# First two units of three projections taken chunk by chunk, their norm's sum moved to the third unit, and an early request for the tanh table

### Which function is being tuned?

```python
def rmsnorm(x, g):
    return x * lax.rsqrt(jnp.mean(x * x, axis=-1, keepdims=True) + RMS_EPS) * g

def rglru_mixer(a, conv_buf, h0, w_in, w_conv, b_conv, w_ga, b_ga, w_gx, b_gx, lam, w_out):
    gate, xb = jnp.split(a @ w_in, 2, axis=-1)
    xc, new_buf = causal_dwconv(xb, conv_buf, w_conv, b_conv)
    r = jax.nn.sigmoid(block_diag(xc, w_ga) + b_ga)
    ig = jax.nn.sigmoid(block_diag(xc, w_gx) + b_gx)
    ...
    y = (jax.nn.gelu(gate) * hs) @ w_out

def conv_ffn(a, buf, w_up, w_conv, b_conv, w_down):
    gate, val = jnp.split(a @ w_up, 2, axis=-1)
    gate_c, new_buf = causal_dwconv(gate, buf, w_conv, b_conv)
    return (jax.nn.gelu(gate_c) * val) @ w_down, new_buf

# each layer
h = h + mixer(rmsnorm(h, norm_mix[i]))
h = h + conv_ffn(rmsnorm(h, norm_ffn[i]), ...)
```

### What does the change do?

A new function `first_pair` issues the matmuls of the first three units of both up projections and of the recurrent projection. It takes chunks 0 to 5 of the first unit, then chunks 0 to 5 of the second, and then chunks 6 and 7 of both. The third unit follows, and the norm's sum goes after its fifth matmul (before: after the first unit's 24). The set of matmuls is the same. ScalarE asks for the tanh table at step 4 of the recurrent stage, ahead of its wait for that step's eviction.

```diff
@@ ScalarE, recurrent stage
                 if i < DC:
                     hi(u + EARLY + 4)
+                if i == 4:
+                    nc.scalar.preload_act_table(ACT.Tanh)
                 if i < DC:
                     act.wait_ge(acc_read, before(u) + 1)
@@ TensorE
+            def first_pair(u, k):
+
+                for c in range(DC - 2):
+                    a_ready(k)(c)
+                    chunk(u, c, aH, aL)
+                for c in range(DC - 2):
+                    chunk(u + 1, c, aH, aL)
+                for c in (DC - 2, DC - 1):
+                    a_ready(k)(c)
+                    chunk(u, c, aH, aL)
+                    chunk(u + 1, c, aH, aL)
+                unit(u + 2, aH, aL, between=lambda i: norm_sum(k) if i == 3 else None)
@@ def ffn(layer)
-                for u in range(u0, u0 + 2 * FC):
-                    unit(u, aH, aL, ready=a_ready(k) if u == u0 else None)
-                    if u == u0:
-                        norm_sum(k)
+                first_pair(u0, k)
+                for u in range(u0 + 3, u0 + 2 * FC):
+                    unit(u, aH, aL)
@@ recurrent projection
-            for i in range(2 * DC):
-                unit(U_XB + i, aH, aL, ready=a_ready(2) if i == 0 else None)
-                if i == 0:
-                    norm_sum(2)
+            first_pair(U_XB, 2)
+            for i in range(3, 2 * DC):
+                unit(U_XB + i, aH, aL)
                 if 3 <= i < DC + 3:
```

### What did one profiled run look like?

The page is one execution under the profiler, slowest core; times in us unless marked ns, Lnnn a source line. Parts: engine busy times, 40 slices in busy tenths (PEclk is TensorE's granted clock), DMA queues, the critical chain, the costliest instruction groups (busy, mean ns, idle before and its releaser), DMA issues.

```text
span 632.7 us, 12818 instructions
## 1 busy us (share of the span) xinstructions
PE 596.3 (94%) x5074; PEld 512.8 (81%) x5074; DVE 459.4 (73%) x844; ACT 364.3 (58%) x617; POOL 239.8 (38%) x259
## 2 busy tenths in 40 slices
PE   7999885898999999999999989998999999999996
PEld 6878664796888888888888768886888888888885
DVE  4688679656588788878678786788877777785432
ACT  6784253657576666556565668546655556663322
POOL 3212225561325554444000299833344455520000
PEclk9999976998999999999999989999999999999998
DMA  9782696234867676668998853025666666778501
GB/s 265 210 216 67 171 275 221 69 94 131 285 181 216 197 199 198 195 200 241 269 262 229 218 166 101 2 70 163 194 190 197 191 197 199 224 216 237 165 7 68
DMA packets 205636, 113.84 MB, mean 180 GB/s; under 512 B 5585, under 2 KB 202305, under 8 KB 205553
## 3 DMA queue, kind: packets, MB, share of 16 engines
q1 hardware_dynamic: 203385, 106.89, 60.1%
q0 software_dynamic: 1680, 5.79, 2.6%
q10 hardware_dynamic: 512, 0.35, 0.2%
HBM read 109.36 MB, written 3.90 MB: 179 GB/s over the span
## 4 chain that ended last, share of the span: by engine, by line
PE 68%; DVE 15%; ACT 5%; DMA 5%; issue 4%; POOL 2%; DVEq 0%; SPq 0%; ACTq 0%; POOLq 0%
PE acc L1405 19%; PE acc L1408 19%; PE acc L1411 19%; DVE w_lo L922 5%; ACT w_hi L582 2%; DMA stage<-in_w_ffn_down 2%; DMA stage<-in_w_attn_in 2%; PE acc L1536 1%; PE acc L1538 1%; PE acc L1537 1%; PE misc L1723 1%; DVE aL L931 1%; DMA area<-in_x_prompt 1%; PE acc L1385 1%; DVE area L1052 1%
## 5 line engine op out<-in xcount | busy, mean ns | idle before, releaser
L1405 PE MATMUL acc<-aH,w_hi 128*128 128x264 f16 (+1 forms) x904 | 251.8, 279 | 2.3 <-DVE aL L931 2.0
L1408 PE MATMUL acc<-aL,w_hi 128*128 128x264 f16 (+1 forms) x904 | 251.6, 278 | 0.0
L1411 PE MATMUL acc<-aH,w_lo 128*128 128x264 f16 (+1 forms) x904 | 251.5, 278 | 0.0
L922 DVE SCALAR_TENSOR_TENSOR w_lo<-stage,w_hi 128x1024 f16<-128x1024 f32 (+1 forms) x155 | 204.1, 1321 | 47.6 <-ACT w_hi L582 47.5
L582 ACT ACTIVATE w_hi<-stage 128x1024 f16<-128x1024 f32 (+1 forms) x155 | 171.5, 1109 | 46.3 <-PE acc L1411 27.5
L1405 PE MATMUL acc<-zH,w_hi 128*128 128x264 f16 x384 | 106.0, 276 | 0.0
L1408 PE MATMUL acc<-zL,w_hi 128*128 128x264 f16 x384 | 106.0, 276 | 0.0
L1411 PE MATMUL acc<-zH,w_lo 128*128 128x264 f16 x384 | 106.0, 276 | 0.0
L1405 PEld LDWEIGHTS acc<-aH,w_hi 128*128 128x128 f16 (+1 forms) x904 | 89.5, 99 | 17.8 <-DVE aL L931 2.5
L1408 PEld LDWEIGHTS acc<-aL,w_hi 128*128 128x128 f16 (+1 forms) x904 | 90.7, 100 | 14.7 <-issue 0.6
L1411 PEld LDWEIGHTS acc<-aH,w_lo 128*128 128x128 f16 (+1 forms) x904 | 90.6, 100 | 13.7
(11 more groups left out here) (401 smaller groups left out, 971.8 us busy)
## 6 DMA issues: line engine op xcount, KB each, us to landing
stage<-in_w_ffn_up SPq DMA_DIRECT2D x88, 512.0 KB, 4.5
stage<-in_w_ffn_down SPq DMA_DIRECT2D x32, 704.0 KB, 5.7
stage<-in_w_attn_in SPq DMA_DIRECT2D x26, 512.0 KB, 5.6
stage<-in_w_rec_in SPq DMA_DIRECT2D x16, 512.0 KB, 4.9
stage<-in_w_attn_out SPq DMA_DIRECT2D x8, 512.0 KB, 3.8
stage<-in_w_rec_out SPq DMA_DIRECT2D x8, 512.0 KB, 3.9
area<-in_x_prompt SPq DMA_DIRECT2D x2, 512.0 KB, 4.8
out_new_k_prompt<-area SPq DMA_DIRECT2D x2, 512.0 KB, 9.4
```

The source lines that it names most:

```text
L922: v.scalar_tensor_tensor(low, stage[:, place_in_line(u) % 4, 0:n, 0:cols], WSCALE, high, ALU.mult, ALU.subtract).then_inc(lo_done, 1)
L1405: t_.matmul(out, high[:, c, :], xH[:, x0 + c, :], start=first and c == 0, stop=False)
L1408: t_.matmul(out, high[:, c, :], xL[:, x0 + c, :], start=False, stop=False)
L1411: ins = t_.matmul(out, low[:, c, :], xH[:, x0 + c, :], start=False, stop=last and c == n - 1)
```

### What were the times without the change?

| | before |
|---|---|
| median of 3 runs | 634.88 us |
| the profiled execution | 634.54 us, span 632.7 us |
| TensorE busy | 596.3 us (94%) |
| VectorE busy | 459.4 us (73%) |
| ScalarE busy | 364.3 us (58%) |
| GpSimd busy | 239.8 us (38%) |
| mean granted clock of TensorE | 0.975 |
| share of the chain that ended last | PE 68%, DVE 15%, ACT 5%, DMA 5% |

### What was expected?

TensorE, busy 94% of the span, was taken to bound the kernel. The terms 3.3 + 0.8 - 0.5 - 0.8 gave +2.8 us on 634.88, so 637.5 us was predicted, range 632 to 642.

### What happened to the run time?

The edit cost 0.64% of the run time.

The changed kernel took 639.12 us (median of 14 runs, 636.64 to 641.17) against 635.20 us before (14 runs, 631.49 to 637.74). The ratio is 1.0064 with a 95% interval of 1.0044 to 1.0083, which is +4.1 us (2.8 to 5.3) of 635.2: slower, by less than 1%. The mean granted clock of TensorE is 0.981 in the changed kernel's trace and 0.975 in the one before, so a lower mean clock is not what made it slower.

The account below looks back on a forecast made before the run.

Parts of the forecast that it names:

- After the waits for `aL` and tanh the granted clock falls, each fall costs 1.7 us, and the waits can be won: Whole span: waits of 2.5 us for aL and 2.1 us for tanh; clock falls to 0.50 and 0.61, roughly 1.7 us each.
- In the first up projection there is no wait for the activations to win: First up projection: no aL wait to win; TensorE already waits 0.3 us on a bank freed by the value eviction.
- The sum moves by 29 matmuls of 0.113 us, 3.3 us, and the chain behind it is one of latencies: First up projection: norm's sum moves from behind 24 matmuls to behind 53; fifth and sixth units start late, about 3.3 us lost.
- Plus 0.8 us for a fall of the clock: First up projection: a likely fall of the clock costs perhaps 0.8 us on top of the 3.3 us.
- The recurrent projection gains 0.5 us, one fall of the clock exchanged for another: Recurrent projection: reciprocal about 1.9 us later, first gate matmul waits some 2 us, nearly eating the won waits; about -0.5 us.
- The second up projection gains 0.8 us: Second up projection: about 2 us of waits and one clock fall go, new waits about 1.2 us at two units; about -0.8 us.
- The sum: Whole kernel: the terms 3.3 + 0.8 - 0.5 - 0.8 add up to +2.8 us on 634.88.
- The way to the other side: Fifth units have more slack, first up projection loses nothing, other two win waits and both clock falls: some 6 us, 629 us.

### Why was the prediction right, and where its terms were off?

Stages are measured here between three small transposes on TensorE that every kernel has: just ahead of the first up projection, behind its units (the first stage), and just ahead of the second up projection (the recurrent stage); the third stage is the rest of the span.

The main cause: the kernel is slower because in the first up projection the norm's sum runs behind 53 matmuls where it ran behind 24. That alone, with the units in their old order, made the kernel 3.1 us slower (ratio 1.0049, 1.0029 to 1.0070) and lengthened the first stage from 135.51 to 139.03 us; the full change makes it 139.04. Taking the first two units chunk by chunk with the sum in its old place cost nothing (135.51 us, ratio 0.9997, 0.9970 to 1.0023). With the first up projection put back and all else changed, the kernel was level with the one before (ratio 0.9994, 0.9969 to 1.0019).

The waits of the kernel before that the first point speaks of, and the table load in the trace ahead of the awaited tanh:

```profile
373.33 1.28 ACT L795 ACT_TABLE_LOAD   x1
...
375.62 1.59 PE L1723 MATMUL misc<-area,scratch 128*128 128x264 f32 x4 [2.09 <-ACT area L795]
...
439.16 0.29 PE L1405 MATMUL acc<-aH,w_hi 128*128 128x264 f16 x1 [1.06 <-DVE aL L931]
...
440.58 0.29 PE L1405 MATMUL acc<-aH,w_hi 128*128 128x264 f16 x1 [0.91 <-DVE aL L931]
```

- **After the waits for `aL` and tanh the granted clock falls, each fall costs 1.7 us, and the waits can be won.** Right for the trace that it was read from; another trace has the waits without the falls. In the kernel before, behind the wait of 2.09 us the clock was 0.61 in 2.40 us, and behind those of 1.06 and 0.91 us it was 0.50 in 2.00 us; behind the `aL` wait of 0.57 us at 356.94 it was 1.00 (356.9 to 360.0). The kernel with the pair and the sum early has waits of 2.10, 1.06 and 0.91 us at the same places and 1.00 behind them. The two kernels give the cost: from the third gate matmul to the fourth the one before takes 5.34 us (375.62 to 380.96) and this one 3.66 us (377.38 to 381.04), so that fall cost 1.68 us; for the other an estimate is 1.6 us, the difference of their third stages (202.67 - 201.03). The `aL` waits are gone in the changed kernel. The load of 1.28 us stands ahead of the awaited tanh in the trace before (373.33), and with the request alone the tanh wait of 2.09 us is gone and one of 0.66 us for the convolution is left.
- **In the first up projection there is no wait for the activations to win.** Right. The trace before has none there; the `aL` waits, 2.5 us in all, belong to the other two projections.
- **The sum moves by 29 matmuls of 0.113 us, 3.3 us, and the chain behind it is one of latencies.** Right. The sum came 3.3 us later. The root, the reciprocal (1.80 us), the eviction, the next weights and the value eviction followed at nearly their old distances, so that TensorE waited 2.20 us at the fifth unit; the value eviction that frees the sixth unit's bank came 3.2 us later. The 0.113 us are what the trace of the changed kernel shows: the 48 matmuls of the first two units start from 176.22 to 181.51 us, 112.6 ns apart.
- **Plus 0.8 us for a fall of the clock.** Too much. The clock did fall, to 0.53 from 189.8 to 193.4, but most of that time would have been a second wait: the next bank was not free before the value eviction ended at 193.71, and the unit that needs it started at 194.21. At the distance of 0.15 us that it had before, the fall cost about 0.35 us. Together the stage lost 3.53 us where 4.1 were forecast.
- **The recurrent projection gains 0.5 us, one fall of the clock exchanged for another.** This is the term with the wrong sign: the recurrent stage lost 0.29 us (128.68 against 128.39). Its own parts (2 us of new wait less 1.28 and 0.6) come to +0.1 and not to -0.5. The wait of the first gate matmul was foreseen at 2 us and measured 1.90. Two things were missed. The convolution chain, a long sequence on GpSimd and VectorE, stayed late, so the third gate matmul waited for it too (1.13 us) and ran 0.10 us later into the stage than before. And no fall was exchanged: the old one went and none came, which gives 1.68 us up to the fourth gate matmul (3.66 us after the third, 5.34 before). But the sixth waited 0.20 us and the eighth 1.02 us for tanh, the eighth behind two table loads that the earlier request does not touch, and the eighth ran again where it did before (19.65 us behind the third, 19.70 before). With the tanh request alone the stage took 127.12 us, so the new order and the late sum take back 1.56 us of it, nearly all ahead of the third gate matmul.
- **The second up projection gains 0.8 us.** Nearly right: the third stage is 0.99 us shorter (201.68 us against 202.67). The `aL` waits (1.97 us) and the fall of the clock (an estimate of 1.6 us, from the first point) went, and new waits of 0.80 and 1.16 us came at the fifth and sixth units, where 1.2 us each were foreseen, and one of 0.45 us at the third, which was not. The parts as forecast (2 and 1.7 us gone, 2.4 us new) come to -1.3 and not to -0.8.
- **The sum.** The forecast of +2.8 us is what the stages of the two traces add up to, 3.53 + 0.29 - 0.99 = 2.83, but by errors that cancel, which is luck: 4.1 was forecast for 3.53, -0.5 for +0.29 and -0.8 for -0.99. The timed difference is +4.1 us (2.8 to 5.3); the trace is at the edge of that interval. The rest is open. Executions of the kernel before may not all have the two falls of the clock that its trace shows, while the forecast counted the one in the second up projection as won; that is argued and not shown. And the stretch ahead of the first up projection, the same code in every kernel here, took from 166.13 us (the kernel before) to 168.61 us in the six traces.
- **The way to the other side**, that the fifth unit had slack enough, did not happen: its weights' low half came 2.20 us too late, and the sixth unit had no slack at all: it waited 0.27 us for its bank even before.

### What carries over to other kernels?

When matmuls are reordered to hide a wait, look at what the moved instructions release: a small sum in the middle of the queue can be the head of a long chain over other engines. Move the waiting matmuls and leave such a sum at the earliest place where its input is ready. Apply a reordering per stage, only where the trace shows the wait that it removes. That the two together make this kernel faster is not shown: the pair with the sum in its old place was run in the first up projection alone, where it had nothing to win, and with the first up projection put back but the sum still late in the other two the kernel was level with the one before.

### What did the runs show of the hardware?

The same wait was followed by a fall of TensorE's clock in one execution and not in another. The kernel before waits 2.09 us at the third gate matmul, and the granted clock is 0.61 in the 2.4 us behind it. The kernel with only the first two units of the first up projection reordered waits 2.10 us at the same place, in a stage of the same code, and has 1.00 behind it; the two waits of 1.06 and 0.91 us in the second up projection also left it at 1.00 (20 matmuls in 2.00 us) where the kernel before had 0.50 (11 in 2.00 us). In two more kernels with that stage unchanged, the one with only the sum moved and the one with only the tanh request, it fell to 0.50 there again (from 447.0 to 449.9 us and from 441.8 to 443.8 us). From the second up projection to the end that kernel was 1.6 us shorter for it (201.03 against 202.67). The recurrent stage was 1.9 us shorter (126.45 against 128.39), but 0.7 of these lie ahead of the third gate matmul, where the wait of 0.57 us for `aL` is missing; 1.2 us lie behind it. A wait of 1.90 us in the changed kernel's recurrent stage was not followed by a fall either (1.00 from 372.4 to 376.0 us). The mean granted clock also varies from run to run, from 0.970 to 0.984: of 26 runs of the kernel before, the 7 with 0.981 or more took 633.45 to 636.07 us, mean 634.4, and the other 19 took 637.0 in the mean. So one profile tells neither that a fall will come nor that a removed wait wins it back.

In the first up projection of the changed kernel a table load took 1.28 us and the next function began 0.01 us after it (182.87 + 1.28, root at 184.16). Another load there began 0.01 us behind the function before it (188.53, behind 187.48 + 1.04). The load for the root sat behind the sum in the first up projection (idle 3.90 us, then the load). In the other two projections of the changed kernel it ran while ScalarE would have waited anyway. First two rows of the kernel before, where the sum starts at 357.54, then those of the changed kernel, where it starts at 365.09 and 448.42:

```profile
357.63 1.28 ACT L599 ACT_TABLE_LOAD   x1
358.93 0.39 ACT L599 ACTIVATE root<-misc 128x264 f32<-128x264 f32 x1
...
362.82 1.28 ACT L599 ACT_TABLE_LOAD   x1
365.74 0.39 ACT L599 ACTIVATE root<-misc 128x264 f32<-128x264 f32 x1 [1.63 <-PE misc L1423]
...
447.16 1.28 ACT L599 ACT_TABLE_LOAD   x1
449.06 0.39 ACT L599 ACTIVATE root<-misc 128x264 f32<-128x264 f32 x1 [0.62 <-PE misc L1423]
```

There the sum's delay cost less. In the recurrent stage the sum came 2.25 us later into the stage than before, but the root begins 0.65 us behind it and no longer 1.39, since the load is already done; so the reciprocal came 1.5 us later (366.16 - 306.94 against 359.35 - 301.64), where the forecast had 1.9. Why the load stands behind the awaited sum in one place and ahead of it in two is open.
